# Eight places for x in the last two tiles of each mixer, and squares behind activations at the second mixer's entry

## The edit

In both mixers the blocks of the last two tiles go by block number: the first four of tile 6 and of tile 7 through places 4 to 7, the last four through places 0 to 3, which the norm no longer needs. The issues of SyncE are put in another order to fit. At the second mixer's entry the squares of tile 2 (`sq2(2, c)`), which stood on ScalarE ahead of the first activations (`gv`), now stand among them, and their sums (`add2`) likewise among the steps `gp_` and `bn` on VectorE.

```diff
     def oring(stage, t, c):
-        if t == NT - 1 and c >= 4:
-            m = 96 + c - 4
-            return m % 4, 16 * (m // 4 + (2 if stage == 0 else 29)), 16 * (1 + (stage == 2))
-        m = 8 * t + c
-        return 4 + m % 4, 16 * (m // 4 + (2 if stage == 0 else 17)), 16 * (m // 4 + (1 if stage == 0 else 16))
+        if t < NT - 2:
+            m = 8 * t + c
+            return 4 + m % 4, 16 * (m // 4 + (2 if stage == 0 else 16)), 16 * (m // 4 + (1 if stage == 0 else 15))
+        n = t - (NT - 2)
+        if c < 4:
+            return 4 + c, 16 * (12 + n + (2 if stage == 0 else 16)), 16 * (12 + n + (1 if stage == 0 else 15))
+        return c - 4, 16 * (24 + n + (2 if stage == 0 else 30)), 16 * (n + (1 if stage == 0 else 3))
...
# ScalarE, entry of the second mixer
-        r(0, 7, 25); ...; r(0, 7, 30); sq2(0, 0); ...; sq2(0, 7); r(0, 7, 31)
-        lnN(2, 0); inN(2, 0); h2(0, 0); ...; h2(0, 7)
-        sq2(2, 0); sq2(2, 1); ...; sq2(2, 7); gv(0, 0); gv(0, 1)
-        gv(0, 2); ...; gv(0, 7); gu(0, 0); rsl(0); rs(0); vnA(0, 0); vnA(0, 2)
+        r(0, 7, 25); ...; r(0, 7, 30); r(0, 7, 31)
+        sq2(0, 0); ...; sq2(0, 7); lnN(2, 0); inN(2, 0)
+        h2(0, 0); ...; h2(0, 7); gv(0, 0); gv(0, 1); sq2(2, 0)
+        sq2(2, 1); gv(0, 2); sq2(2, 2); gv(0, 3); sq2(2, 3); gv(0, 4); sq2(2, 4); gv(0, 5); sq2(2, 5); gv(0, 6)
+        sq2(2, 6); gv(0, 7); sq2(2, 7); gu(0, 0); rsl(0); rs(0); vnA(0, 0); vnA(0, 2)
...
# VectorE, entry of the second mixer
-        tmp2(0, 7); fx(0, 7, 1, 3); add2(2, 1); add2(2, 2); fx(0, 7, 1, 4); add2(2, 3); ...; fx(0, 7, 1, 7)
-        add2(2, 5); gp_(0, 0); add2(2, 6); add2(2, 7); gp_(0, 1); bn(0, 0); gp_(0, 2); bn(0, 1); gp_(0, 3); ...
+        tmp2(0, 7); fx(0, 7, 1, 3); fx(0, 7, 1, 4); fx(0, 7, 1, 5); fx(0, 7, 1, 6); fx(0, 7, 1, 7)
+        gp_(0, 0); gp_(0, 1); bn(0, 0); gp_(0, 2); add2(2, 1); bn(0, 1); gp_(0, 3); add2(2, 2); ag(0, 0); ...
...
# SyncE, end of the first mixer
-        ... xst0(5, 3); xo0(7, 4); xo0(5, 4); xo0(7, 5); xo0(5, 5); xo0(7, 6)
-        xo0(7, 7); xo0(5, 6); xo0(5, 7); xst0(5, 4); xst0(5, 5); xst0(5, 6); xst0(5, 7)
-        xo0(6, 0); ...; xo0(6, 3); xf(0, 0, 0); xf(0, 0, 1); xf(0, 0, 2); xst0(6, 0); xst0(6, 1)
-        xst0(6, 2); xst0(6, 3); xo0(6, 4); xo0(6, 5); xo0(6, 6); xf(0, 0, 3); xo0(6, 7); xst0(6, 4); xst0(6, 5)
-        xst0(6, 6); xo0(7, 0); xst0(6, 7)
-        xo0(7, 1); xo0(7, 2); xo0(7, 3); xst0(7, 0); ...; xst0(7, 7)
+        ... xst0(5, 3); xo0(5, 4); xo0(6, 4); xo0(5, 5); xo0(6, 5); xo0(5, 6)
+        xo0(6, 6); xo0(5, 7); xo0(6, 7); xst0(5, 4); xst0(5, 5); xst0(5, 6); xst0(5, 7)
+        xo0(6, 0); ...; xo0(6, 3); xf(0, 0, 0); xf(0, 0, 1); xf(0, 0, 2); xst0(6, 0); xst0(6, 1)
+        xst0(6, 2); xst0(6, 3); xst0(6, 4); xst0(6, 5); xst0(6, 6); xst0(6, 7)
+        xf(0, 0, 3); xo0(7, 0); ...; xo0(7, 7)
+        xst0(7, 0); ...; xst0(7, 7)
...
# SyncE, end of the second mixer
-        xn2(7, 7, 1); xst2(5, 0); xo2(7, 4); xst2(5, 1); xo2(7, 5); xst2(5, 2); xo2(7, 6); xo2(5, 4); xo2(7, 7)
-        xst2(5, 3); xo2(5, 5); xo2(5, 6); xst2(5, 4); xo2(5, 7); xst2(5, 5); xst2(5, 6); xo2(6, 0); xst2(5, 7)
-        xo2(6, 1); xo2(6, 2); xo2(6, 3); xst2(6, 0); xf(1, 0, 1); xf(1, 0, 0); xf(1, 0, 3); xst2(6, 1); xf(1, 0, 2)
-        xst2(6, 2); xst2(6, 3); xo2(6, 4); ...; xo2(6, 7); xst2(6, 4); ...; xst2(6, 7)
-        xo2(7, 0); ...; xo2(7, 3); xst2(7, 0); ...; xst2(7, 7)
+        xn2(7, 7, 1); xst2(5, 0); xst2(5, 1); xst2(5, 2); xo2(5, 4); xo2(6, 4); xst2(5, 3); xo2(5, 5); xo2(6, 5)
+        xo2(5, 6); xo2(6, 6); xst2(5, 4); xo2(5, 7); xo2(6, 7); xst2(5, 5); xst2(5, 6); xo2(6, 0); xst2(5, 7)
+        xo2(6, 1); xo2(6, 2); xo2(6, 3); xst2(6, 0); ...; xst2(6, 3); xf(1, 0, 0); xf(1, 0, 1)
+        xf(1, 0, 2); xf(1, 0, 3); xst2(6, 4); xst2(6, 5); xst2(6, 6); xst2(6, 7)
+        xo2(7, 0); ...; xo2(7, 7); xst2(7, 0); ...; xst2(7, 7)
```

More of the change, by code:

```diff
@@ L344, in nring @@
         m = 16 * (t - 2) + 8 * b + c
-        return m % 4, 16 * (m // 4 + (2 if stage == 0 else 29))
+        return m % 4, 16 * (m // 4 + (2 if stage == 0 else 30))
     def oring(stage, t, c):
-        if t == NT - 1 and c >= 4:
-            m = 96 + c - 4
-            return m % 4, 16 * (m // 4 + (2 if stage == 0 else 29)), 16 * (1 + (stage == 2))
-        m = 8 * t + c
-        return 4 + m % 4, 16 * (m // 4 + (2 if stage == 0 else 17)), 16 * (m // 4 + (1 if stage == 0 else 16))
+        if t < NT - 2:
[5 more added lines that the diff above has]
+        return c - 4, 16 * (24 + n + (2 if stage == 0 else 30)), 16 * (n + (1 if stage == 0 else 3))
     bank_of = {}
@@ L975, in sq2 @@
                 if c % 2 == 0:
-                    w.wait_ge(g.xl[c // 2], 16 * (28 - t))
+                    w.wait_ge(g.xl[c // 2], 16 * (29 - t))
                 ins = act(mh[t][:, c, :], mx_[:, c, :], AF.Square)
@@ L1126, in scalar_program @@
         h2(1, 2); h2(1, 3); r(0, 7, 21); h2(1, 4); h2(1, 5); r(0, 7, 22); h2(1, 6); h2(1, 7); r(0, 7, 23); r(0, 7, 24)
[L1127 to L1133, removed]
+        r(0, 7, 25); r(0, 7, 26); r(0, 7, 27); r(0, 7, 28); r(0, 7, 29); r(0, 7, 30); r(0, 7, 31)
+        sq2(0, 0); sq2(0, 1); sq2(0, 2); sq2(0, 3); sq2(0, 4); sq2(0, 5); sq2(0, 6); sq2(0, 7); lnN(2, 0); inN(2, 0)
+        h2(0, 0); h2(0, 1); h2(0, 2); h2(0, 3); h2(0, 4); h2(0, 5); h2(0, 6); h2(0, 7); gv(0, 0); gv(0, 1); sq2(2, 0)
+        sq2(2, 1); gv(0, 2); sq2(2, 2); gv(0, 3); sq2(2, 3); gv(0, 4); sq2(2, 4); gv(0, 5); sq2(2, 5); gv(0, 6)
+        sq2(2, 6); gv(0, 7); sq2(2, 7); gu(0, 0); rsl(0); rs(0); vnA(0, 0); vnA(0, 2); gv(1, 0); gu(0, 1); gv(1, 1)
+        gu(0, 2); lnN(2, 2); gu(0, 3); gv(1, 2); inN(2, 2); gv(1, 3); gu(0, 4); gv(1, 4); gu(0, 5); gv(1, 5); gu(0, 6)
+        gv(1, 6); gu(0, 7)
         h2(2, 0); h2(2, 1); h2(2, 2); gv(1, 7); h2(2, 3); h2(2, 4); gu(1, 0); h2(2, 5); rsl(1); rs(1); h2(2, 6)
@@ L1403, in hid2 @@
                 k = (fc + 8) % 16 // 2
-                w.wait_ge(g.xs[k], 16 * (30 if k >= 4 else 2))
+                w.wait_ge(g.xs[k], 16 * (28 if k >= 4 else 4))
             elif not (l == 0 and t == 0):
@@ L1679, in vector_program @@
         fx(0, 7, 1, 0); tmp2(0, 2); tmp2(0, 3); fx(0, 7, 1, 1); tmp2(0, 4); tmp2(0, 5); fx(0, 7, 1, 2); tmp2(0, 6)
[L1680 to L1692, removed]
+        tmp2(0, 7); fx(0, 7, 1, 3); fx(0, 7, 1, 4); fx(0, 7, 1, 5); fx(0, 7, 1, 6); fx(0, 7, 1, 7)
+        gp_(0, 0); gp_(0, 1); bn(0, 0); gp_(0, 2); add2(2, 1); bn(0, 1); gp_(0, 3); add2(2, 2); ag(0, 0); bn(0, 2)
@@ new lines, in vector_program @@
+        gp_(0, 4); add2(2, 3); bn(0, 3); gp_(0, 5); add2(2, 4); ag(0, 1); bn(0, 4); gp_(0, 6); add2(2, 5); bn(0, 5)
+        gp_(0, 7); add2(2, 6); ag(0, 2); bn(0, 6); add2(2, 7); rb(0); bn(0, 7); ag(0, 3); rb(1); rb(2); rb(3); rb(4)
+        rb(5); rb(6); rb(7); gp_(1, 0); nb(0); vnD(0, 1); vnD(0, 3); gp_(1, 1); t1m(0, 0); bn(1, 0); ym_(0, 0)
+        t1m(0, 1); bn(1, 1); ym_(0, 1); ag(1, 0); t1m(0, 2); gp_(1, 2); ym_(0, 2); t1m(0, 3); gp_(1, 3); bn(1, 2)
+        ym_(0, 3); t1m(0, 4); tmp2(2, 0); tmp2(2, 1); gp_(1, 4); bn(1, 3); ym_(0, 4); ag(1, 1); bn(1, 4); t1m(0, 5)
@@ new lines, in vector_program @@
+        gp_(1, 5); ym_(0, 5); bn(1, 5); t1m(0, 6); ag(1, 2); ym_(0, 6); gp_(1, 6); bn(1, 6); t1m(0, 7); ym_(0, 7)
+        tmp2(2, 2); gp_(1, 7); tmp2(2, 3); tmp2(2, 4); bn(1, 7); tmp2(2, 5); ag(1, 3); o2(0, 0); o2(0, 1); tmp2(2, 6)
+        nb(1); o2(0, 2); vnD(1, 1); vnD(1, 3); tmp2(2, 7); o2(0, 3); add2(3, 1); add2(3, 2); t1m(1, 0); add2(3, 3)
+        ym_(1, 0); gp_(2, 0); o2(0, 4); t1m(1, 1); o2(0, 5); bn(2, 0); ym_(1, 1); gp_(2, 1); add2(3, 4); t1m(1, 2)
+        o2(0, 6); bn(2, 1); ym_(1, 2); ag(2, 0); o2(0, 7)
@@ L1881, in ringfree @@
                 return
-            if m >= 96:
-                w.wait_ge(g.xs[m % 4], 16 * (1 + (stage == 2)))
-                return
             t, c = 2 + m // 16, m % 8
@@ L1897, in xo0 @@
         def xo0(t, c):
-            s, val, _ = oring(0, t, c)
-            if s < 4:
-                ringfree(0, 96 + c - 4)
+            s, val, last = oring(0, t, c)
+            if t == NT - 2 and s < 4:
+                ringfree(0, 96 + s)
             else:
@@ L1903, in xo0 @@
                 w.wait_ge(g.sq, 16)
-                w.wait_ge(g.xs[s], 16 * ((8 * t + c) // 4))
+                w.wait_ge(g.xs[s], last - 16)
             ld(xr[:, s, :], x_d[t, :, c, :], g.xl[s])
@@ L1982, in xo2 @@
         def xo2(t, c):
-            s, val, _ = oring(2, t, c)
+            s, val, last = oring(2, t, c)
             w.wait_ge(g.tmp, 8 * 18)
-            if s < 4:
-                ringfree(2, 96 + c - 4)
+            if t == NT - 2 and s < 4:
+                ringfree(2, 96 + s)
             elif 8 * t + c >= 4:
-                w.wait_ge(g.xs[s], 16 * (15 + (8 * t + c) // 4))
+                w.wait_ge(g.xs[s], last - 16)
             fstored(t, c)
@@ L2018, in sync_program @@
         xn0(7, 0, 1); xn0(7, 1, 1); xn0(7, 2, 1); xn0(7, 3, 1); xn0(7, 4, 1); xst0(5, 0); xn0(7, 5, 1); xst0(5, 1)
```

(20 more changed lines are left out.)

## The program it belongs to

```python
for layer in range(2):
    h = rmsnorm(x, norm_mix_g[layer]) * (1 + sc1) + sh1
    if layer == 0:                       # first mixer
        p = h @ w_in0                    # short convolution and gated recurrence on the columns of p
        y = concat(y_a, y_b) @ w_out0
    else:                                # second mixer
        u, v = split(gelu(h @ w_in1 + b_in1))
        v = layernorm(v)
        y = (u * (W_s v + b_s)) @ w_out1 # W_s: causal, in chunks of 128 positions
    x = x + g1 * y
    h = rmsnorm(x, norm_ffn_g[layer]) * (1 + sc2) + sh2
    x = x + g2 * (square(relu(h @ w_ff1)) @ w_ff2)
out = rmsnorm(x, final_g)
```

## Where the time went without the edit

| what | value |
|---|---|
| median of 3 runs | 2923.38 us (2852.05 to 3052.06) |
| profiled execution | 2849.72 us; span of its slowest core 2848.1 us |
| TensorE (PE) matmuls busy | 2714.3 us, 95% of the span |
| VectorE (DVE), ScalarE (ACT), GpSimd (POOL) busy | 1415.4, 1274.4, 80.1 us |
| chain that ended last | 85% PE, 6% DMA, 5% ACT, 2% DVE |
| median time to landing, 256 KB load from `x`, from `xs`, store to `xs` | 6.4, 4.6, 4.7 us |

### Profiler output for the unedited kernel

How to read it: one execution, slowest core, us unless ns; L and a number is a source line. 1 busy time by engine, 2 the same in 40 slices (tenths; PEclk the granted TensorE clock), 3 DMA queues, 4 the chain that set the end, 5 groups by cost and what they waited for, 6 DMA issues and landing times.

```text
span 2848.1 us, 36960 instructions; the slowest of 8 cores (2819.8 to 2848.1 us)
## 1 busy us (share of the span) xinstructions
PE 2714.3 (95%) x13953; PEld 1266.1 (44%) x14229; DVE 1415.4 (50%) x2609; ACT 1274.4 (45%) x2027; POOL 80.1 (3%) x99
## 2 busy tenths in 40 slices
PE   3999999979999999999999999988999999999998
PEld 1444444434444444444444444433444444444443
DVE  1788888873323323323233788862435435335243
ACT  3788888772323313213224676742424324224232
POOL 1000000000000000000000000000000000000000
PEclk8999999989999999999999999998999999999999
DMA  9885555498514034032067467779011011011000
GB/s 179 130 180 127 134 134 134 115 169 172 112 26 89 33 57 89 16 74 75 12 119 138 138 179 210 199 163 190 1 60 60 1 59 60 1 59 60 1 30 30
DMA packets 171121, 271.45 MB, mean 95 GB/s; under 512 B 11072, under 2 KB 84544, under 8 KB 170944
## 3 DMA queue, kind: packets, MB, share of 16 engines
q1 hardware_dynamic: 86480, 194.61, 22.7%
q0 software_dynamic: 84464, 74.45, 19.0%
HBM read 276.37 MB, written 67.11 MB: 121 GB/s over the span
## 4 chain that ended last, share of the span: by engine, by line
PE 85%; DMA 6%; ACT 5%; DVE 2%; issue 2%; SPq 0%; DVEq 0%; another core or an unknown queue 0%; ACTq 0%; POOLq 0%
PE ps L373 85%; ACT sb_arena L779 4%; DMA sb_arena<-ada_w 2%; DMA xs<-sb_arena 1%; DMA sb_arena<-xs 1%; ACT L776 1%; DVE sb_arena L1184 1%; DMA sb_arena<-x 1%; DVE sb_arena L1181 1%; DMA sb_arena<-w_in 1%; SPq L1864 0%; PE ps L377 0%; DVE sb_arena L1470 0%; DVE sb_arena L1261 0%
## 5 line engine op out<-in xcount | busy, mean ns | idle before, releaser
L373 PE MATMUL ps<-sb_arena 128*128 128x512 bf16 (+3 forms) x12918 | 2669.2, 365 | 71.6 <-ACT sb_arena L779 20.6
L373 PEld LDWEIGHTS ps<-sb_arena 128*128 128x128 bf16 (+1 forms) x13185 | 1221.8, 98 | 1486.7 <-issue 70.8
L1181 DVE TENSOR_TENSOR sb_arena<-sb_arena 128x512 bf16<-128x512 bf16 (+4 forms) x1266 | 684.6, 554 | 782.9 <-ACT sb_arena L779 757.9
L779 ACT ACTIVATE sb_arena<-ps 128x512 bf16<-128x512 f32 (+1 forms) x705 | 412.5, 596 | 1087.0 <-PE ps L373 970.8
L1184 DVE SCALAR_TENSOR_TENSOR sb_arena<-ps,sb_modc,sb_arena 128x512 f32<-128x512 f32 x384 | 286.6, 749 | 503.5 <-PE ps L373 465.3
L779 ACT ACTIVATE sb_arena<-sb_arena 128x512 f32<-128x512 f32 (+5 forms) x736 | 401.4, 578 | 259.1 <-DVE sb_arena L1184 79.6
L779 ACT ACTIVATE sb_arena<-sb_arena,sb_modc,sb_s1c 128x512 bf16<-128x512 f32 x256 | 200.0, 808 | 113.1 <-DVE sb_arena L1181 94.4
L776 ACT ACT_TABLE_LOAD x120 | 154.0, 1283 | 2.1
L1184 DVE SCALAR_TENSOR_TENSOR sb_arena<-sb_arena,sb_vcol 128x512 f32<-128x512 f32 x128 | 90.8, 747 | 10.0 <-ACT sb_arena L779 9.8
L1181 DVE TENSOR_TENSOR sb_arena<-ps,sb_arena 128x512 f32<-128x512 f32 (+1 forms) x128 | 87.0, 682 | 16.7 <-PE ps L373 15.8
L1184 DVE SCALAR_TENSOR_TENSOR sb_arena<-sb_arena,ps 128x128 f32<-128x128 f32 x256 | 86.7, 344 | 12.0 <-PE ps L373 8.2
(11 more groups left out here) (39 smaller groups left out, 198.0 us busy)
## 6 DMA issues: line engine op xcount, KB each, us to landing
sb_arena<-x SPq DMA_DIRECT2D x160, 256.0 KB, 6.4
sb_arena<-xs SPq DMA_DIRECT2D x160, 256.0 KB, 4.6
sb_arena<-xs SPq DMA_DIRECT2D x72, 512.0 KB, 6.5
xs<-sb_arena SPq DMA_DIRECT2D x128, 256.0 KB, 4.7
sb_arena<-w_ff POOLq DMA_DIRECT2D x32, 1024.0 KB, 21.1
sb_arena<-ada_w POOLq DMA_DIRECT2D x48, 512.0 KB, 9.0
xs<-sb_arena SPq DMA_DIRECT2D x32, 512.0 KB, 2.9
out<-sb_arena SPq DMA_DIRECT2D x32, 512.0 KB, 2.7
```

Of the source, the lines that this page charges most:

```text
L373: ins = e.matmul(out, lhsT, rhs, start=start, stop=stop, skip_group_check=skip)
L779: return e.activation(out=out, in_=in_, func=func, **kw)
L1181: return e.tensor_tensor(out=out, in0=in0, in1=in1, op=op)
```

## Expected

TensorE was taken to bound the kernel, with only stage-change gaps able to shrink. Gains of about 6 us (first end), 9 (second end) and 4 (entry), 19 us off the profiled 2849.7, gave 2831 us, range 2808 to 2890.

## Timing with the edit

New time over old: 1.0028, so close to no change.

The changed kernel takes 1.0028 times the time of the kernel before (95% interval 1.0017 to 1.0040), with medians of 2863.15 and 2854.23 us over 16 runs each. It is about 8 us slower (0.0028 times 2854), well within 2%, and on the other side of the 19 us that were forecast. Some executions of either kernel are longer by 50 us and more, which is how the first three runs before came to a median of 2923 us; the ratio leaves such disturbed executions out.

The account below looks back on a forecast made before the run.

Parts of the forecast that it names:

- TensorE bounds the kernel: Whole kernel: TensorE's waits for VectorE and ScalarE come to 26.1 + 24.0 us; only gaps where a stage changes can shrink.
- the term for the first mixer's end: First mixer's end: loading tile 6's second four blocks early takes a store-and-load round off VectorE's path; about 6 us back.
- The term for the second mixer's end: Second mixer's end: the same early loading of tile 6's second four blocks; about 9 us back of 9.7 us idle.
- the forecast of 4 us: Second mixer's entry: ScalarE stood behind a 10.84 us load before its first activations; about 4 us back of 5.3 idle.
- come back among the activations: Second mixer's entry: later squares' loads start only after the earlier squares, so part of the 10.84 us load wait returns.
- The slower outcome: Moved load and tile 7's four more late loads each cost TensorE a 10.84 us transfer, nothing gained: 2871 us.

## Looking back

### Why the prediction was wrong

The forecast was 19 us faster: 6 from the first mixer's end, 4 from the second mixer's entry, 9 from the second mixer's end. Measured was 1.0028 times the time before (1.0017 to 1.0040), about 8 us slower; by medians over the eight cores, the first end lost 12.1 us, the entry gained 2.3 and the second end lost 0.8. The main cause is a single issue in SyncE's order: the load of the last quarter of the next stage's first tile was put behind the last stores of tile 6. VectorE now waits 13.7 to 15.7 us for it on every core, with TensorE behind. Put ahead of those stores again, everything else kept, that load left the changed kernel at 0.9984 (0.9965 to 1.0003) of the time before; put late in the kernel before, alone, it cost 1.0057 (1.0039 to 1.0075).

- That TensorE bounds the kernel and only the gaps at the stage changes can move was right. Within the second mixer and the second channel mixer the two kernels agree to 0.3 us by the cores' medians.
- The step that failed is the term for the first mixer's end. The prediction said that the load would move behind the stores and that VectorE would wait for it there, gave that wait no cost in the sum, and counted 6 us back. The wait put in is the way from tile 6's last residual add through a store's issue, the load and the squares: 15.32 us on the profiled core, 14.02 of it the transfer, and 13.7 to 15.7 us over the cores. The wait taken away was read from the profiled core, the slowest, whose adds waited 10.7 us in four pieces; the median core waited 2.3 us and the fastest not at all. So the way from the first mixer's last scan to the channel mixer's first hidden block became 12.1 us longer (37.1 to 49.2 us, medians of the cores), where 6 less were forecast. With the load ahead of the stores, the eight places make it 35.3 us, 1.8 less than before.
- The term for the second mixer's end failed too. It was 9 us, and the stretch from the last batch statistic to the second channel mixer's first hidden block came out 0.8 us longer (65.8 to 66.6). Here as well the price came from the slowest core: its adds of tile 6 waited 6.2 us for loads, the median core's 1.7. These waits are gone, but two others stand against that. The loads of the next stage's first tile stand behind four stores here as well, and VectorE's sums over them wait 8.03 us on the profiled core where it was 2.89 before (medians of the cores 6.6 and 3.3). And tile 7's loads stand behind tile 6's last stores, though half of their places come free well before. Putting four of those loads ahead of the stores, so that they were out 14 us before the first store, took the stretch from 66.6 to 60.6 us and the kernel to 0.9988 (0.9977 to 0.9999). The wait of the sums was not tried by itself; with the four loads ahead it was still 8.31 us on the slowest core.

The sums in question, and before also two adds of tile 6, in the kernel before and then in the changed one (VectorE):

```profile
1898.33 1.90 DVE L1181 TENSOR_TENSOR sb_arena<-sb_arena 128x512 f32<-128x512 f32 x3 [2.89 <-ACT sb_arena L779]
...
1916.06 0.75 DVE L1184 SCALAR_TENSOR_TENSOR sb_arena<-ps,sb_modc,sb_arena 128x512 f32<-128x512 f32 x1 [5.50 <-DMA sb_arena<-xs]
1917.54 0.75 DVE L1184 SCALAR_TENSOR_TENSOR sb_arena<-ps,sb_modc,sb_arena 128x512 f32<-128x512 f32 x1 [0.73 <-DMA sb_arena<-xs]
```

```profile
1914.58 1.90 DVE L1186 TENSOR_TENSOR sb_arena<-sb_arena 128x512 f32<-128x512 f32 x3 [8.03 <-ACT sb_arena L784]
```

- At the entry the forecast of 4 us came near, but by luck. The change gained 2.3 us there by the cores' medians; with the old order put back in the changed kernel the same way took 3.6 us longer, and the kernel 1.0047 (1.0033 to 1.0060) of the time before. The wait that the change aims at, TensorE's for ScalarE's activations, did not shrink: 5.3 and 4.9 us on the two profiled cores, but 1.6 to 5.3 us over the eight cores before (median 3.1) and 4.9 to 7.3 after (median 6.0). What went away is TensorE's wait for VectorE just ahead of it, 3.8 us on every core before and on none after: the diff also moves the last activation of the stage before, `r(0, 7, 31)`, ahead of eight squares, so the last hidden block no longer stands behind them. The prediction did not name this half of the change. The two halves were not tried apart; with both put back, both waits were as before (3.8 us on every core, and 1.9 to 5.5 us, median 3.0). TensorE's waits at the entry, two before and one after, on the profiled cores:

```profile
PE ps L373 <- ACT sb_arena L779: 5.3, 1, 5.3
PE ps L373 <- DVE sb_arena L1181: 3.8, 1, 3.8
```

```profile
PE ps L378 <- ACT sb_arena L784: 4.9, 1, 4.9
```

- The wait for ScalarE grew by way of SyncE. The loads of tile 2's second reading wait for its squares, now later; in SyncE's order the last store of the stage before stands behind two of these loads, and the load of the bias rows waits for that store to land (4.15 us in the chain). VectorE waits 4.0 to 6.5 us for those rows on every core, where no core waited for them before, nor with the old order put back. That a part would "come back among the activations" was right in kind; all of it came back, and more. The way through SyncE is read from the chain of the profiled core.

```profile
DVE sb_arena L1189 <- DMA sb_arena<-rows: 4.0, 1, 4.0
```

- The slower outcome that the prediction allowed for named the right mechanism but priced it at 22 us, for a moved load and for more late loads, with nothing gained. The moved load alone made the loss, 12.1 us in its stretch; for the four more late loads no cost was found at the first mixer's end, where with them and the load ahead of the stores that way took 35.3 us, against 37.1 in the kernel before.

### What to carry to other kernels

When one engine issues all transfers in a fixed order, a new wait ahead of an issue is a wait for everything behind it: for each issue that a change moves back, write down which engine's program stands on its landing, and price it with what a transfer takes at that place (here 14.02 us), not with the median of its kind (6.2 us). Price what is taken away over all cores: the slowest core's row can be several times the median, here 10.7 us against 2.3. And order the issues by when their places come free and when their data are wanted, rather than by tile.

### What the runs showed of the hardware

SyncE's order holds back transfers whose own conditions are met. At the second mixer's end SyncE issued nothing for 22.3 us while it waited for a residual add, and four loads whose places came free in that time stood behind the four stores that waited for that add and the three after it.

```profile
SPq L132 <- DVE sb_arena L1189: 67.8, 17, 22.3
```

The Trainium skill, "DMA: Bandwidth & Descriptors", section "Anatomy of one DMA — SWDGE (gpsimd) path", says that DMA engines do not wait on semaphores and that any such wait happens at the issuing sequencer before dispatch. That section is on transfers issued by GpSimd; for SyncE's own, the row above agrees in that the wait of 22.3 us stands on SyncE's sequencer (SPq).

A load of 512 KB lands in 6.2 us in the median of the changed kernel's page, but the one on which VectorE stood took 14.02 us, with the DMA share at 0.96 in its stretch; issued some 8 us ahead of tile 6's last residual add, in the experiment that puts it ahead of four stores, it took 9.74 us. The DMA share over 600 to 640 us was 0.97 in both, so the runs do not show what makes the difference.
